# Router products with the hidden tile as the stationary operand

## The chip, the core and the metric

The kernel runs on one core of a Trainium2 chip. The metric is the device time of one execution in microseconds (us). A core has several engines with a queue each: TensorE (PE, matrix products and transpositions; its loads of stationary operands are listed apart as PEld), VectorE (DVE), ScalarE (ACT), GpSimd (POOL), and SyncE (SP), which issues transfers. They wait for each other through semaphores. PE reads from the on-chip memory SBUF and writes to the accumulators in PSUM; DVE and ACT read PSUM.

## What is computed

The kernel is one layer of an encoder, applied to 1024 prompt tokens and 256 sample tokens with 1024 features. The change lies in the router, the first line of the experts' part:

```
x = x + einsum('bte,ed->btd', concat([ya, yb]), w_out)        # output projection
h = rms_norm(x, ffn_norm_w)
# ExpertChoiceMoE(h):
aff = softmax(einsum('nd,de->ne', xt, w_router).astype(float32), axis=-1)   # 16 experts
gates, idx = top_k(aff.T, cap)                                # each expert chooses tokens
ye = per expert: (silu(xe @ wg) * (xe @ wu)) @ wd * gates     # xe = xt[idx]
out = sum of ye at idx
```

All 1280 tokens have a logit for each of 16 experts: h of 1280 x 1024 times w_router of 1024 x 16, in fp32.

## The kernel before

The tokens are cut into TT = 10 tiles of P = 128, and the 1024 features into KT = 8 blocks of 128. Every engine has its program written out by hand, in the order in which its queue works it off; the semaphores stand in the code. Attention comes first, then a stage in which the output projection, the second norm and the router are computed, then the choice of experts, then the 16 experts. The change is in the second of these.

That stage has a loop over t = 0 to 11 on PE, DVE and ACT; iteration t works on the projection of tile t, on h of tile t - 1 and on the softmax of tile t - 2. In iteration t PE does, in this order:

- `wo_half(t, 0)`: 24 projection matmuls (L591 to L593 in `three`), first half of the columns of tile t, into S;
- `logits_turn(t - 2)` (L801): transposes the 16 x 128 logits lTs of tile t - 2 into 128 x 16 in O;
- the turns of h2t of tile t - 1 (L586, eight transpositions in two groups of four into PT), behind a wait for h2_ready;
- `y_turn(t + 1)`: the same for the next tile's attention output yt, which SP loads from HBM; each group of four needs its half of PT emptied (turned_copied);
- `wo_half(t, 1)`: 24 more projection matmuls;
- `router(t - 1)` (L792): eight fp32 products, one per block of features, accumulated in G. The 16 router columns wrt[:, k, :] are the stationary operand and the 128 tokens of h2T[:, k, :] move, so the logits come out turned, experts on partitions;
- `aff_turn(t - 2)` (L807): transposes the softmax of tile t - 2 for the choice of experts.

O and G are the two halves of the PSUM tile OG, and both appear as OG in the trace.

DVE in iteration t adds the residual (x2t, L1502), scales it to h2t (L1512) with the factor rsx that ACT (the square, L1176) and POOL make, copies the turned h from PT to h2T (L1519, two copies, which also free PT), takes the low part of the turned yt (L1481), takes the minimum of the negated logits of tile t - 2 from O (L1526, `lg` and `nmax`), finishes the softmax (L1529, L1531) after ACT's exponential (L1183), copies G to lTs (L1535), and copies the transposed softmax to affT (L1487). The next x2t stands behind that copy in DVE's queue. SP loads the rows xt and yt of tile t + 1 (L536, L539) when x2t of tile t - 1 is made. After the loop DVE chooses the tokens (L1543 onward).

Of the kernel before, what the change touches and what calls it, by code (L numbers as in the profile page):

```python
# [8 lines left out]
F32 = mybir.dt.float32  # L9
# [6 lines left out]
P = 128  # L16
# [4 lines left out]
TT = T // P  # L21
# [6 lines left out]
NE, FF = 16, 2816  # L28
# [148 lines left out]
def build(nc, x_prompt, x_sample, mix_norm_w, w_in, na_rpb, na_norm_w, t5_table, lambda_q1,  # L177
# [26 lines left out]
    K = 1024  # L204
# [3 lines left out]
    def at(name, shape, dt, off):  # L208
        size = int(np.prod(shape[1:])) * (2 if dt == BF16 else 4)
        top[0] = max(top[0], off + size)  # L210
        return nc.alloc_sbuf_tensor_at(name, list(shape), dt, offset=BASE + off)

    def after(name, shape, dt):

        off, size = place[0], int(np.prod(shape[1:])) * (2 if dt == BF16 else 4)
        place[0] += -(-size // 32) * 32
        return at(name, shape, dt, off)
# [41 lines left out]
    identf = after("identf", [P, P], F32)  # L259
# [24 lines left out]
    h2T = at("h2T", [P, KT, P], F32, 120 * K)  # L284
# [6 lines left out]
    wrt = at("wrt", [P, KT, NE], F32, 76 * K)  # L291
    lg = at("lg", [P, 2, NE], F32, 76 * K + 512)
    eg = at("eg", [P, 2, NE], F32, 76 * K + 640)
    zer = at("zer", [P, NE], F32, 76 * K + 768)
# [1 line left out]
    selT = at("selT", [P, TT, NE], BF16, 77 * K)  # L296
    cumT = at("cumT", [P, TT, NE], BF16, 77 * K + 320)
    tri = at("tri", [P, P], BF16, 77 * K + 640)
    lTs = at("lTs", [NE, P], F32, 78 * K + 128)
    one = at("one", [P, P], BF16, 77 * K + 896)  # L300
    g_rest = at("g_rest", [P, TT, NE], F32, 79 * K)
    place[0] = R0
# [38 lines left out]
    O, G = OG[:, 0, :], OG[:, 1, :]  # L341
# [11 lines left out]
    def sem(name):  # L353
        return nc.alloc_semaphore(name)
# [31 lines left out]
    x2_ready, h2_ready, x2_stored, h2_stored = sem("x2_ready"), sem("h2_ready"), sem("x2_stored"), sem("h2_stored")  # L386
    ss2_ready, rs2_ready = sem("ss2_ready"), sem("rs2_ready")
    logits_ready, logits_neg, logits_exp = sem("logits_ready"), sem("logits_neg"), sem("logits_exp")
    lT_copied, logits_turned = sem("lT_copied"), sem("logits_turned")
    aff_ready, affT_ready = sem("aff_ready"), sem("affT_ready")  # L390
    sel_ready, selT_ps, selT_ready, pos_ps = sem("sel_ready"), sem("selT_ps"), sem("selT_ready"), sem("pos_ps")
    ng_ready = sem("ng_ready")
# [61 lines left out]
    with nc.Block() as block:  # L454
# [124 lines left out]
        def _(pe):  # L579

            def turn(f, blocks):

                if f >= 2:
                    pe.wait_ge(turned_copied, f - 1)
                for m, src in enumerate(blocks):
                    mm = pe.transpose(PT[0:src.shape[1], f % 2, m * P:(m + 1) * P], src, identf[:, :])  # L586
                mm.then_inc(turned, 1)
# [177 lines left out]
            def y_turn(t):  # L765
                pe.wait_ge(y_in[t % 2], 32 * (t // 2 + 1))
                for c in range(2):
                    turn(wo_fill["y", t] + c, [yt[t % 2][:, b * P:(b + 1) * P] for b in range(4 * c, 4 * c + 4)])

            def wo_half(t, c):  # L770
                if c == 0:
                    if t == 0:
                        pe.wait_ge(scores_read, 2 * STEPS)
                    if t >= 2:
                        pe.wait_ge(mixed_read, t - 1)
                    pe.wait_ge(turned_copied, wo_fill["y", t] + 2)
                cols = slice(c * 512, (c + 1) * 512)
                for k in range(KT):
                    mm = three(S[:, t % 2, cols], yT_h[:, t % 2, k, :], yT_l[:, t % 2, k, :],
                               wo_h[:, k, cols], wo_l[:, k, cols], k == 0, k == KT - 1)  # L780
                if c == 1:
                    mm.then_inc(mixed_ready, 1)

            def router(t):
                pe.wait_ge(turned_copied, wo_fill["h", t] + 2)
                if t == 0:
                    pe.wait_ge(wrt_in, 32)
                    pe.wait_ge(out_read, STEPS)
                else:
                    pe.wait_ge(lT_copied, t)  # L790
                for k in range(KT):
                    mm = pe.matmul(G[0:NE, 0:P], wrt[:, k, :], h2T[:, k, :],  # L792
                                   start=(k == 0), stop=(k == KT - 1))
                mm.then_inc(logits_ready, 1)

            def logits_turn(t):

                pe.wait_ge(lT_copied, t + 1)
                if t >= 1:
                    pe.wait_ge(affT_ready, t)  # L800
                pe.transpose(O[:, 0:NE], lTs[:, :], identf[0:NE, 0:NE]).then_inc(logits_turned, 1)  # L801

            def aff_turn(t):
                pe.wait_ge(aff_ready, t + 1)
                if t >= 1:
                    pe.wait_ge(affT_ready, t)
                pe.transpose(O[0:NE, 256:256 + P], aff[:, t, :], identf[:, :]).then_inc(selT_ps, 1)  # L807
# [4 lines left out]
            for t in range(TT + 2):  # L812
                if t < TT:
                    wo_half(t, 0)
                if t >= 2:
                    logits_turn(t - 2)
                if 1 <= t <= TT:
                    pe.wait_ge(h2_ready, t)
                    for c in range(2):
                        turn(wo_fill["h", t - 1] + c, [h2t[:, b * P:(b + 1) * P] for b in range(4 * c, 4 * c + 4)])  # L820
                if t + 1 < TT:
                    y_turn(t + 1)
                if t < TT:
                    wo_half(t, 1)
                if 1 <= t <= TT:
                    router(t - 1)
                if t >= 2:
                    aff_turn(t - 2)
# [3 lines left out]
            for t in range(TPR):  # L832
                mm = pe.transpose(S[:, 0, t * 48:(t + 1) * 48], sel[:, t * P:(t + 1) * P], identf[0:48, 0:48])
# [435 lines left out]
        def _(dve):  # L1269
# [142 lines left out]
            for s in range(NAS):  # L1412
                j, t = s // TT, s % TT
# [8 lines left out]
            for n in range(3 * TT):  # L1422
                b, t = n // TT, n % TT
# [36 lines left out]
            for s in range(NAS, STEPS):  # L1460
                j, t = s // TT, s % TT
# [22 lines left out]
            def affT_copy(t):  # L1484
                dve.wait_ge(selT_ps, t + 1)
                r0, c0 = (0, t) if t < TPR else (32, t - TPR)
                dve.tensor_copy(affT[r0:r0 + NE, c0 * P:(c0 + 1) * P],  # L1487
                                O[0:NE, 256:256 + P]).then_inc(affT_ready, 1)
# [5 lines left out]
            for t in range(TT + 2):  # L1494
                u = t - 1
                if 1 <= t <= TT:
                    dve.wait_ge(mixed_ready, t)
                    dve.wait_ge(y_in[u % 2], 32 * (u // 2 + 1))
                    if u >= 1:
                        dve.wait_ge(x2_stored, 16 * u)  # L1500
                        dve.wait_ge(h2_ready, u)
                    own(dve.tensor_tensor(x2t[:, :], S[:, u % 2, :], xt[:, u % 2, :], ALU.add))  # L1502
                    own.wait()
                    dve.sem_inc(mixed_read, 1)
                    dve.sem_inc(x2_ready, 1)
                    dve.wait_ge(rs2_ready, t)
                    if u == 0:
                        dve.wait_ge(wrt_in, 32)
                    if u >= 1:
                        dve.wait_ge(turned, wo_fill["h", u - 1] + 2)  # L1510
                        dve.wait_ge(h2_stored, 16 * u)
                    dve.scalar_tensor_tensor(h2t[:, :], x2t[:, :], rsx[:, TT + u:TT + u + 1], fwb[:, :],  # L1512
                                             ALU.mult, ALU.mult).then_inc(h2_ready, 1)
                    for c in range(2):
                        f = wo_fill["h", u] + c
                        dve.wait_ge(turned, f + 1)
                        if u >= 1 and c == 0:
                            dve.wait_ge(logits_ready, u)
                        dve.tensor_copy(h2T[:, 4 * c:4 * c + 4, :],  # L1519
                                        PT[:, f % 2, :].rearrange("p (k n) -> p k n", k=4)).then_inc(turned_copied, 1)  # L1520
                if t + 1 < TT:
                    y_lows(t + 1)
                if t >= 2:
                    u = t - 2
                    dve.wait_ge(logits_turned, u + 1)
                    dve.tensor_tensor_reduce(lg[:, u % 2, :], O[:, 0:NE], zer[:, :],  # L1526
                                             -1.0, BIG, ALU.add, ALU.min, nmax[:, u:u + 1]).then_inc(logits_neg, 1)
                    dve.wait_ge(logits_exp, u + 1)
                    own(dve.reciprocal(rl1[:, u:u + 1], lsum[:, 0, u, 0:1]))  # L1529
                    own.wait()  # L1530
                    dve.tensor_scalar(aff[:, u, :], eg[:, u % 2, :], rl1[:, u:u + 1], None,  # L1531
                                      ALU.mult).then_inc(aff_ready, 1)
                if 1 <= t <= TT:
                    dve.wait_ge(logits_ready, t)
                    dve.tensor_copy(lTs[:, :], G[0:NE, 0:P]).then_inc(lT_copied, 1)  # L1535
                if t >= 2:
                    affT_copy(t - 2)

# [364 lines left out]
```

## Time and profile before

| | |
|---|---|
| median of 3 runs | 2943.42 us (2942.47 to 2946.52) |
| the profiled execution | 2942.94 us, span of its trace 2941.2 us |
| busy, share of the span | PE 93%, PEld 87%, DVE 67%, ACT 59%, POOL 32% |
| chain that ended last, by engine | PE 85%, DVE 5%, ACT 5%, issue 2%, DMA 2% |
| projection and router stage | from about 744 to 913 us of the span |
| choice of experts | from 912.7 us |

The chain that ended last is followed back from the last instruction, at each step to what released it. "Issue" is time in which an engine waited for nothing that the profile shows. In the lists by line an fp32 product or transposition shows its stationary operand as partitions x columns behind an asterisk (128*16: 128 partitions, 16 columns), then the moving operand. The granted clock is a share of TensorE's full 2.4 GHz; it is granted at one of two levels, 2.4 or 1.2 GHz.

### The profile page before, as it was taken

What the parts mean: (1) busy time and instruction counts of PE and PEld (TensorE: products, weight loads), DVE (VectorE), ACT (ScalarE), POOL (GpSimd) and SP (SyncE); (2) the same over time, 40 slices, a digit from 0 to 9 for tenths busy, and PEclk for the clock granted to TensorE, in tenths of its full rate; (3) what the DMA queues carried; (4) which work ended last, traced back from release to release, by engine and by line L of the source; (5) the groups of instructions that cost most, each with busy time, mean ns of one, the idle gap of its engine ahead of it and who ended that gap; (6) DMA issues with size and microseconds to landing.
All of it is one profiled execution on the core that took longest, in us unless ns stands there. A gap on an engine that the chain in (4) does not pass through costs nothing.

```text
span 2941.2 us, 55066 instructions
## 1 busy us (share of the span) xinstructions
PE 2748.2 (93%) x23414; PEld 2558.5 (87%) x23414; DVE 1961.2 (67%) x2201; ACT 1728.4 (59%) x2605; POOL 935.4 (32%) x695
## 2 busy tenths in 40 slices
PE   4999999998993799999999999999999999999994
PEld 4877798776772699999999999999999999999994
DVE  4332224556337678787787887877878778787784
ACT  3166623556211467676676676766766767667673
POOL 1204210112310234243253442533425334343252
PEclk9999999999996899999999999999999999999997
DMA  6411010102243588898888879888789888888885
GB/s 172 106 36 47 25 52 29 38 31 99 103 162 122 181 310 282 307 317 288 305 295 296 316 268 328 305 296 314 270 307 325 282 302 297 305 317 276 318 289 192
DMA packets 353598, 654.80 MB, mean 223 GB/s; under 512 B 25223, under 2 KB 80647, under 8 KB 352839
## 3 DMA queue, kind: packets, MB, share of 16 engines
q1 hardware_dynamic: 341291, 606.41, 58.5%
q0 software_dynamic: 12064, 44.87, 5.3%
q8 instruction: 187, 3.06, 0.4%
q14 instruction: 56, 0.46, 0.0%
HBM read 615.82 MB, written 39.62 MB: 223 GB/s over the span
## 4 chain that ended last, share of the span: by engine, by line
PE 85%; DVE 5%; ACT 5%; issue 2%; DMA 2%; POOL 1%; SPq 0%; POOLq 0%; DVEq 0%; ACTq 0%
PE S L887 29%; PE OG L887 14%; PE S L890 13%; PE OG L890 7%; PE S L591 3%; PE S L593 3%; PE S L592 3%; PE PT L586 2%; ACT E L1084 2%; PE OG L591 2%; PE OG L593 2%; PE OG L592 2%; PE S L651 1%; DVE E L1387 1%; DMA va_st<-in_w_in_dram 1%
## 5 line engine op out<-in xcount | busy, mean ns | idle before, releaser
L1601 DVE TENSOR_TENSOR wl<-stg,wh 128x2048 bf16<-128x2048 f32 (+1 forms) x544 | 1235.1, 2275 | 347.8 <-ACT wh L1198 347.6
L1198 ACT ACTIVATE wh<-stg 128x2048 fp32r<-128x2048 f32 (+1 forms) x544 | 1011.1, 1862 | 215.4 <-PE S L890 141.2
L1860 POOL TENSOR_TENSOR hx<-hh,hx 128x320 fp32r<-128x320 f32 x176 | 403.5, 2293 | 992.7 <-ACT hx L1242 992.7
L887 PE MATMUL S<-X,wh 128*128 128x320 f32 x3760 | 592.6, 312 | 1.4 <-DVE X L1606 1.2
L887 PEld LDWEIGHTS S<-X,wh 128*128 128x128 f32 x3760 | 556.0, 188 | 3.2 <-DVE X L1606 1.3
L887 PE MATMUL S<-hx,wh 128*128 128x320 f32 x1892 | 320.0, 315 | 0.0
L887 PE MATMUL OG<-X,wh 128*128 128x320 f32 x1872 | 298.9, 312 | 0.0
L890 PE MATMUL S<-Xb,wl 128*128 128x160 bf16 x3760 | 290.1, 233 | 0.0
L887 PEld LDWEIGHTS S<-hx,wh 128*128 128x128 f32 x1892 | 280.0, 188 | 0.9
L887 PEld LDWEIGHTS OG<-X,wh 128*128 128x128 f32 x1872 | 277.1, 188 | 0.8
L890 PEld LDWEIGHTS S<-Xb,wl 128*128 128x128 bf16 x3760 | 258.9, 98 | 12.0
L1084 ACT ACTIVATE E<-E,nmax 128x1024 f32<-128x1024 f32 (+1 forms) x80 | 81.7, 1021 | 154.2 <-DVE nmax L1387 154.2
L1242 ACT ACTIVATE hx<-hh 128x320 fp32r<-128x320 f32 x176 | 82.6, 469 | 143.2 <-DVE hh L1633 143.2
L890 PE MATMUL S<-hb,wl 128*128 128x160 bf16 x1892 | 163.1, 233 | 0.0
L1760 POOL TENSOR_TENSOR ca<-lsum,half 128x20 f32<-128x20 f32 (+3 forms) x10 | 24.1, 2408 | 436.3 <-ACT o_all L1116 278.7
L887 PE MATMUL OG<-hx,wh 128*128 128x320 f32 x924 | 159.8, 315 | 0.0
L890 PE MATMUL OG<-Xb,wl 128*128 128x160 bf16 x1872 | 149.2, 233 | 0.0
L1862 POOL CAST hb<-hx 128x320 bf16<-128x320 f32 x176 | 141.5, 804 | 0.0
L890 PEld LDWEIGHTS S<-hb,wl 128*128 128x128 bf16 x1892 | 128.7, 98 | 14.6
L887 PEld LDWEIGHTS OG<-hx,wh 128*128 128x128 f32 x924 | 137.9, 188 | 0.5
L890 PEld LDWEIGHTS OG<-Xb,wl 128*128 128x128 bf16 x1872 | 129.7, 98 | 6.0
L1214 ACT ACTIVATE glo<-S 128x320 f32<-128x320 f32 x117 | 51.2, 438 | 139.6 <-PE S L890 139.6
(255 smaller groups left out, 4400.3 us busy)
## 6 DMA issues: line engine op xcount, KB each, us to landing
stg<-in_w_gate_dram SPq DMA_DIRECT2D x80, 2048.0 KB, 8.4
stg<-in_w_up_dram SPq DMA_DIRECT2D x80, 2048.0 KB, 10.9
stg<-in_w_down_dram SPq DMA_DIRECT2D x64, 2048.0 KB, 12.0
stg<-in_w_down_dram SPq DMA_DIRECT2D x32, 1536.0 KB, 10.7
stg<-in_w_gate_dram SPq DMA_DIRECT2D x16, 1024.0 KB, 5.3
stg<-in_w_up_dram SPq DMA_DIRECT2D x16, 1024.0 KB, 5.7
w_st<-in_w_in_dram SPq DMA_DIRECT2D x20, 512.0 KB, 3.8
yt<-mixed SPq DMA_DIRECT2D x10, 512.0 KB, 4.5
```

The lines of the kernel that those rows point to most:

```text
L586: mm = pe.transpose(PT[0:src.shape[1], f % 2, m * P:(m + 1) * P], src, identf[:, :])
L591: pe.matmul(out, lhs_h, rhs_h, start=first, stop=False)
L592: pe.matmul(out, lhs_h, rhs_l, start=False, stop=False)
L593: return pe.matmul(out, lhs_l, rhs_h, start=False, stop=last)
L887: pe.matmul(out, w, x, start=first, stop=False, skip_group_check=True)
L890: return pe.matmul(out[:, 0:CT], w, x, start=False, stop=last, skip_group_check=True)
L1084: act.activation(e, e, ACT.Exp, scale=-1.0, bias=nmax[:, col:col + 1], accum_out=lsum[:, j % 2, t, hf:hf + 1]).then_inc(exp_done, 1)
L1198: act.activation(piece_conv(wh, g), piece_stage(g), ACT.Copy).then_inc(rounded, 1)
L1242: act.activation(hx[:, j - 1:j + 1, 0:CT], hh[:, :, :], ACT.Copy).then_inc(hidden_hi, 1)
L1601: dve.tensor_tensor(piece_conv(wl, g), piece_stage(g), piece_conv(wh, g).bitcast(F32), ALU.subtract).then_inc(split, 1)
L1860: pool.tensor_tensor(hx[:, f, CT:2 * CT], hh[:, :, :], hx[:, f, 0:CT].bitcast(F32), ALU.subtract).then_inc(hidden_ready, 1)
L1862: pool.tensor_copy(hb[:, f, :], hx[:, f, 0:CT].bitcast(F32)).then_inc(hidden_b, 1)
```

## The change

In `router` the operands are exchanged: h2T[:, k, :], 128 x 128, is stationary and the 16 columns of wrt[:, k, :] move. The result lies in G as 128 tokens x 16 experts. `logits_turn`, the tile lTs, DVE's copy into it and the semaphores lT_copied and logits_turned are gone. DVE takes the minimum from G, on logits_ready; `router(t)` waits until the minimum of tile t - 1 has been taken (logits_neg).

```
-                    pe.wait_ge(lT_copied, t)
+                    pe.wait_ge(logits_neg, t)
                 for k in range(KT):
-                    mm = pe.matmul(G[0:NE, 0:P], wrt[:, k, :], h2T[:, k, :],
+                    mm = pe.matmul(G[:, 0:NE], h2T[:, k, :], wrt[:, k, :],
                                    start=(k == 0), stop=(k == KT - 1))
                 mm.then_inc(logits_ready, 1)
-
-            def logits_turn(t):
-
-                pe.wait_ge(lT_copied, t + 1)
-                if t >= 1:
-                    pe.wait_ge(affT_ready, t)
-                pe.transpose(O[:, 0:NE], lTs[:, :], identf[0:NE, 0:NE]).then_inc(logits_turned, 1)
...
                 if t < TT:
                     wo_half(t, 0)
-                if t >= 2:
-                    logits_turn(t - 2)
...
                     u = t - 2
-                    dve.wait_ge(logits_turned, u + 1)
-                    dve.tensor_tensor_reduce(lg[:, u % 2, :], O[:, 0:NE], zer[:, :],
+                    dve.wait_ge(logits_ready, u + 1)
+                    dve.tensor_tensor_reduce(lg[:, u % 2, :], G[:, 0:NE], zer[:, :],
                                              -1.0, BIG, ALU.add, ALU.min, nmax[:, u:u + 1]).then_inc(logits_neg, 1)
...
-                if 1 <= t <= TT:
-                    dve.wait_ge(logits_ready, t)
-                    dve.tensor_copy(lTs[:, :], G[0:NE, 0:P]).then_inc(lT_copied, 1)
                 if t >= 2:
                     affT_copy(t - 2)
```

The line numbers of the changed kernel are 1 to 11 lower: the projection is L589 to L591 there, the turns L584, the router L790, the transposition of the softmax L798, the minimum L1515, the copy to affT L1476.

PE in iteration t = 3, between the two halves of the projection, before:

```order
L593 MATMUL S<-wo_h,yT_l 128x512
L801 MATMUL OG<-identf,lTs 128x16 [waits affT_ready,lT_copied]
L586 MATMUL PT<-identf,h2t 128x128 [waits turned_copied,h2_ready]
L586 MATMUL PT<-identf,h2t 128x128 x3
L586 MATMUL PT<-identf,h2t 128x128 [waits turned_copied]
```

and in the changed kernel:

```order
L590 MATMUL S<-wo_l,yT_h 128x512
L591 MATMUL S<-wo_h,yT_l 128x512
L584 MATMUL PT<-identf,h2t 128x128 [waits turned_copied,h2_ready]
L584 MATMUL PT<-identf,h2t 128x128 x3
L584 MATMUL PT<-identf,h2t 128x128 [waits turned_copied]
```

The transposition L801 and its two waits are gone, and the turns of h2t follow the projection matmul.

PE at the end of iteration t = 3, around the router, before:

```order
L592 MATMUL S<-wo_l,yT_h 128x512
L593 MATMUL S<-wo_h,yT_l 128x512
L792 MATMUL OG<-h2T,wrt 16x128 [waits lT_copied,turned_copied]
L792 MATMUL OG<-h2T,wrt 16x128 x7
L807 MATMUL OG<-identf,aff 16x128 [waits affT_ready,aff_ready]
L591 MATMUL S<-wo_h,yT_h 128x512 [waits turned_copied,mixed_read]
```

and in the changed kernel:

```order
L590 MATMUL S<-wo_l,yT_h 128x512
L591 MATMUL S<-wo_h,yT_l 128x512
L790 MATMUL OG<-wrt,h2T 128x16 [waits logits_neg,turned_copied]
L790 MATMUL OG<-wrt,h2T 128x16 x7
L798 MATMUL OG<-identf,aff 16x128 [waits affT_ready,aff_ready]
L589 MATMUL S<-wo_h,yT_h 128x512 [waits turned_copied,mixed_read]
```

The eight products stand in the same place with a result of 128 x 16 in place of 16 x 128, and wait for the minimum in place of the copy.

DVE from the turned yt of iteration t = 2 to the next scaling, before:

```order
L1481 TENSOR_TENSOR yT_l<-PT,yT_h 128x512 [waits turned_hi] x2
L1526 ISA lg,nmax<-OG,zer 128x16 [waits logits_turned]
L1526 ISA nmax 128x1
L1529 RECIPROCAL rl_106<-lsum 128x1 [waits logits_exp]
L1531 TENSOR_SCALAR aff<-eg,rl_106 128x16 [waits dve_own]
L1535 COPY lTs<-OG 16x128 [waits logits_ready]
L1487 COPY affT<-OG 16x128 [waits selT_ps]
L1502 TENSOR_TENSOR x2t<-S,xt 128x1024 [waits x2_stored,h2_ready,y_in0,mixed_ready]
```

and in the changed kernel:

```order
L1470 TENSOR_TENSOR yT_l<-PT,yT_h 128x512 [waits turned_hi] x2
L1515 ISA lg,nmax<-OG,zer 128x16 [waits logits_ready]
L1515 ISA nmax 128x1
L1518 RECIPROCAL rl_106<-lsum 128x1 [waits logits_exp]
L1520 TENSOR_SCALAR aff<-eg,rl_106 128x16 [waits dve_own]
L1476 COPY affT<-OG 16x128 [waits selT_ps]
L1491 TENSOR_TENSOR x2t<-S,xt 128x1024 [waits x2_stored,h2_ready,y_in0,mixed_ready]
```

The copy to lTs is gone; the copy to affT and the next x2t move up by one place.

## Rows read from the trace of the kernel before

**Rows 1.** Busy time by stretch: us, each engine (instructions), clock, DMA share, GB/s.

```profile
780.00:905.00 125.00, 116.99 (x627) 92.66 (x626) 46.72 (x95) 20.29 (x46) 14.74 (x32) 0.99 0.50 188
```

**Rows 2.** Chain of waits in t = 3: start us, us, what.

```profile
794.80 0.23 PE S L593
795.02 0.16 PE OG L801
...
795.81 0.70 DVE h2T L1519
```

**Rows 3.** Timeline, t = 3: start us, us, engine, line, operation, count [idle before].

```profile
793.29 1.28 DVE L1512 SCALAR_TENSOR_TENSOR h2t<-x2t,rsx,fwb 128x1024 f32<-128x1024 f32 x1 [2.29 <-POOL rsx L1701]
...
794.63 0.39 PE L593 MATMUL S<-wo_h,yT_l 128*128 128x512 f32 x1
...
794.95 0.13 PEld L801 LDWEIGHTS OG<-identf,lTs 16*128 16x128 f32 x1 [0.35 <-issue]
```

**Rows 4.** Timeline, t = 1, PE and DVE.

```profile
763.35 0.40 PE L593 MATMUL S<-wo_h,yT_l 128*128 128x512 f32 x1
...
763.59 1.04 PE L586 MATMUL PT<-identf,h2t 128*128 128x128 f32 x8
...
764.23 1.29 DVE L1519 COPY h2T<-PT 128x512 f32<-128x512 f32 x2 [1.06 <-PE PT L586]
```

**Rows 5.** Timeline, t = 4: issue of yt and its first use.

```profile
807.39 0.43 SPq L539 DMA_DIRECT2D yt<-mixed  x1
...
812.39 0.73 PEld L586 LDWEIGHTS PT<-identf,yt 128*128 128x128 f32 x6 [0.65 <-DMA yt<-mixed]
```

**Rows 6.** DMA issues from 806.9 to 813 us: count, KB each, us to landing.

```profile
yt<-mixed SPq DMA_DIRECT2D x1, 512.0 KB, 4.8
```

**Rows 7.** Chain of waits in t = 7.

```profile
854.75 5.08 DMA yt<-mixed
```

**Rows 8.** Timeline, end of t = 2, PE and DVE.

```profile
787.10 0.39 PE L593 MATMUL S<-wo_h,yT_l 128*128 128x512 f32 x1
...
787.42 1.92 PE L792 MATMUL OG<-h2T,wrt 128*16 128x128 f32 x16
...
789.27 0.28 PE L807 MATMUL OG<-identf,aff 128*16 128x128 f32 x1
...
789.59 0.28 DVE L1487 COPY affT<-OG 16x128 f32<-16x128 f32 x1
```

**Rows 9.** Loads by line and form, whole span: count, busy us, mean ns, idle before.

```profile
L694 PEld LDWEIGHTS OG<-V,PTs 128*128 128x128 f32 x544 | 66.5, 198 | 30.4 <-ACT PTs L1095 24.6 <-issue 5.3
...
L792 PEld LDWEIGHTS OG<-h2T,wrt 128*16 128x16 f32 x160 | 15.4, 101 | 6.8 <-issue 3.2 <-DVE h2T L1519 1.2
...
L592 PEld LDWEIGHTS S<-wq_l,hT_h 128*128 128x128 f32 x80 | 15.4, 192 | 0.0
...
L862 PEld LDWEIGHTS PT<-identf,xes 32*128 32x128 f32 x128 | 12.9, 139 | 11.4 <-issue 11.4
```

**Rows 10.** Timeline, PE in the v projection.

```profile
442.37 0.28 PE L592 MATMUL S<-wq_l,hT_h 128*128 128x128 f32 x1
442.48 0.27 PE L593 MATMUL S<-wq_h,hT_l 128*128 128x128 f32 x1
```

**Rows 11.** Timeline, loads of two small transposes among the experts.

```profile
2755.31 0.20 PEld L862 LDWEIGHTS PT<-identf,xes 32*128 32x128 f32 x2 [0.17 <-issue]
```

**Rows 12.** Timeline, DVE in t = 2.

```profile
783.35 0.16 DVE L1526 CUSTOM_DVE_ANT_0 lg<-OG,zer 128x16 f32<-128x16 f32 x1
```

**Rows 13.** Timeline, t = 10 and 11, PE and DVE.

```profile
906.26 0.08 DVE L1526 DVE_READ_ACCUMULATOR2_ANT nmax<- 128x1 f32 x1
...
906.31 3.60 PE L792 MATMUL OG<-h2T,wrt 128*16 128x128 f32 x16 [0.78 <-DVE h2T L1519]
...
909.83 0.28 PE L807 MATMUL OG<-identf,aff 128*16 128x128 f32 x1
...
910.92 0.17 DVE L1526 CUSTOM_DVE_ANT_0 lg<-OG,zer 128x16 f32<-128x16 f32 x1 [0.39 <-PE OG L801]
```

More of the change, by code:

```diff
@@ L298, in build @@
     tri = at("tri", [P, P], BF16, 77 * K + 640)
-    lTs = at("lTs", [NE, P], F32, 78 * K + 128)
     one = at("one", [P, P], BF16, 77 * K + 896)
@@ L388, in build @@
     logits_ready, logits_neg, logits_exp = sem("logits_ready"), sem("logits_neg"), sem("logits_exp")
-    lT_copied, logits_turned = sem("lT_copied"), sem("logits_turned")
     aff_ready, affT_ready = sem("aff_ready"), sem("affT_ready")
```

## The prediction

> **What bounds the kernel now.** The page first: its chain that ended last is mostly lines of TensorE (PE). The change touches only the stretch in which the output projection and the router are computed, from about 744 to 913 us. So I looked at the busy time there: from 780 to 905 us PE is busy for 117 of 125 us, at a granted clock of 0.99, with DVE busy for 47 us [rows 1]. PE sets the pace, and what leaves PE's stream there is worth its time; what leaves DVE is worth something only where PE waits for DVE. The chain of waits around t = 3 shows such a place [rows 2]: a projection matmul (0.23 us in the chain), the turn of the logits (L801), the turns of h, then DVE's first copy of h2T. The reader is to see that L801 is in that chain, and that PE waits for DVE's copy behind it.
>
> The stage has iterations t = 0 to 11, one per token tile and two to empty it, and I count by t. L801 stands on PE's stream in t = 2 to 9, in t = 10 beside DVE's work, and in t = 11 in the last chain ahead of the choice of experts.
>
> **Part 1: the logits turn leaves PE (t = 2 to 9).** In t = 3 the last projection matmul starts at 794.63, the load for L801 at 794.95 with 0.35 us of idle on the load side, h2t is ready at 793.29 + 1.28 = 794.57 [rows 3], and DVE begins its first copy of h2T at 795.81 [rows 2]: 1.18 us after the last projection matmul. In t = 1 the kernel has no logits turn yet, and there the same distance is 764.23 - 763.35 = 0.88 us, with the first turn of h 0.24 us behind the last projection matmul [rows 4]. So a tile without the turn is 1.18 - 0.88 = 0.30 us shorter up to that copy. That is more than L801's own place in the chain (0.16 us), because a stationary tile of another shape isn't loaded ahead: the 0.32 us between 794.63 and 794.95 are 0.09 us longer than the 0.23 us of a projection matmul.
>
> What is late next? Two things. h2t is done at 794.57, before the last projection matmul starts, so its turn can begin in its place, with next to nothing to spare. The second is the transfer of the next yt rows, which PE turns behind the copy. In t = 4 it is issued at 807.39 and takes 4.8 us, so it is there at 812.19; PE begins its load at 812.39 [rows 5, 6], so only 0.2 us can be had. In t = 7 PE waits for it already (5.08 us in the chain, from its issue at 854.75 [rows 7]), so nothing can be had. The same three rows leave 0.4 us or more in t = 2, 3, 5, 6 and 8, five tiles; t = 9 has no yt left to turn. The transfers are issued when x2t is made, which the change doesn't move within an iteration. Sum: 6 x 0.30 + 0.2 + 0 = 2.0 us off. Bounds: 0.09 + 0 in every tile, if the transfers or h2t come out later (8 x 0.09 = 0.7 us), and 8 x 0.30 = 2.4 us.
>
> **Part 2: the router matmuls with operands exchanged.** Before, 16 columns of the router are stationary and 128 columns of h move; each fp32 product stands in the trace as two records, 16 per tile. They take 1.92 us, the last 0.28 of it, so (1.92 - 0.28) / 15 = 0.109 us from start to start [rows 8]. After, 128 columns are loaded and 16 move. No row shows an fp32 product of two records with few moving columns, so I bound it. A load of 16 fp32 columns takes 101 ns and one of 128 columns 198 ns [rows 9]. The nearest row for the pace is the v projection, where 128 x 128 loads of nearly the same length (192 ns [rows 9]) feed matmuls of only 128 moving columns: they start at 442.37 and 442.48, 0.11 us apart [rows 10], where the projection matmuls with four times as many moving columns stand 0.23 us apart. So there the load sets the pace, at 0.111 us over many of them. I take 0.111 us: 16 x (0.111 - 0.109) = +0.03 us per tile. On the other side the entry gap of 0.32 us ahead of the router (787.10 to 787.42 [rows 8]) has 0.09 us too many, of the kind that Part 1 found at a change of shape; a load of 128 x 128 needs none. Together -0.06 us per tile, in nine tiles at full clock -0.5 us.
>
> Lower bound: two transposes with loads of 128 columns and 32 moving columns have their loads done within 0.20 us, one of them 0.139 us, so 0.06 to 0.07 us apart [rows 9, 11]; at 0.065 us a tile would lose 16 x 0.044 = 0.7 us. These are transposes of one record each, and their load is shorter than the one wanted here (0.139 against 0.198 us). Upper bound: a load that nothing hides, 0.198 us each, 16 x 0.089 = +1.4 us per tile. The v projection's row is nearest, having the load's length and a moving side that is already shorter than the load.
>
> The Trainium skill (TensorE: Matmul & The Clock Gate, section "LDWEIGHTS (loading the stationary operand)") says that a load's time goes with the number of stationary columns and not with the contraction rows, about columns / 1.2 in ns. That speaks against the change: by it the fewer moving columns are paid back in full by the longer loads. By its figure a load is 107 ns, and 16 of them would make a tile 16 x 0.002 = 0.03 us shorter instead of 0.03 us longer, an estimate from that page. The load rows agree with its direction (101 ns for 16 columns, 198 for 128).
>
> **Part 3: DVE.** Ten copies to lTs of 0.28 us leave. Until now the copy of affT starts at 789.59, where PE's transposition for it ends at 789.27 + 0.28 = 789.55 [rows 8]: it can't start more than 0.04 us sooner, and x2t, the square, the scale and h2t hang on it. So the copy's removal is worth nothing in the steady iterations; PE's transposition covers it. Without that cover it would be up to 0.28 us a tile.
>
> **Part 4: the new wait.** The router of tile t may overwrite G only when the minimum of tile t - 1 has been taken from it; it waited for the copy to lTs before. Behind the router in PE's queue stand the transposition of aff and the next half projection, and DVE's affT copy waits for the former. In t = 2 the minimum starts at 783.35 [rows 12] and the router at 787.42: 4 us to spare, and it is free. Only in t = 10, where no projection lies between, it is close: the minimum is done at 906.26 + 0.08 = 906.34, while the router started at 906.31 [rows 13]: about +0.1 us with the signal's way.
>
> **Part 5: the end of the stage.** Beside this chain nothing on PE or DVE is left to do. The last router, in t = 10, starts at 906.31 and takes 3.60 us where it took 1.92 in t = 2: TensorE is at the lower of its two clock levels there (1.2 instead of 2.4 GHz), about 0.225 us a record. Loads of 128 columns should keep that pace. Then come the copy to lTs, affT, L801 and the minimum at 910.92. After the change the transposition ends at 909.83 + 0.28 = 910.11 [rows 13], affT is copied, and the minimum follows 0.2 to 0.3 us behind the copy's start, at about 910.4: 0.5 us off.
>
> No DMA and no queue of SP, POOL or ACT changes its order.
>
> **Sum.** -2.0 - 0.5 + 0.1 - 0.5 = -2.9 us. The profiled execution took 2942.94 us (span 2941.2, so 1.7 us lie around it); 2942.94 - 2.9 = 2940.0. It was 0.5 us under the median of 2943.42, so against the median I forecast 2940.5 us, 0.1% less. What follows, the choice of experts on DVE and then PE-bound experts, should only move forward. A measurement of this kernel can tell about 0.2% (5.9 us) from no change; I expect less.
>
> **The rivals.**
> 1. The gain of Part 1 is taken by the yt transfers or by h2t. For it: t = 7 waits already, t = 4 has 0.2 us, h2t almost none. Then Part 1 is 0.7 us: -0.7 - 0.5 + 0.1 - 0.5 = -1.6, 2941.8 us. Chance 0.20.
> 2. The load is no limit and the short moving side wins. At 0.065 us a record nine tiles lose 0.7 us each (6.3), the tile at half clock twice that (1.4), in place of Part 2's 0.5: -2.4 - 7.7 = -10.1, 2933.3 us. For it: the transposes. Against it: the v projection, where half as much moving work as the load needs has left the load's pace. Chance 0.08.
> 3. Slower: a moving side of 16 columns is too short to hide a load, so that load and product follow each other. At 0.198 us a record it is +1.4 in nine tiles and twice that in the last: 12.6 + 2.8 - 2.4 = +13.0, 2956.4 us. It makes the kernel slower than before when the pace is worse than 0.109 + 2.4 / (16 x 11) = 0.123 us, and by over 0.2% beyond about 0.156 us. Against it: the v projection again, where loads overlap. Chance 0.08.
> 4. It doesn't do what it says, because the new wait binds. 4 us in every steady tile speak against it: under 0.01.
>
> **How the numbers follow.** The forecast, -2.9, has 0.64; rival 1 0.20; rivals 2 and 3 0.08 each. The forecast and rival 1 hold 0.84 and reach, with Part 1's bounds and paces of about 0.09 to 0.115 us, from 2937 to 2942.5; the three runs of before lie 4 us apart, so I give 2936.5 to 2944.5. Faster by over 0.2% (under 2937.5): rival 2 and the lower edge of the forecast, 0.13. Slower by over 0.2%: most of rival 3, 0.06. Within: 0.81.
>
> **What would show it.** Right: the router's loads are 128 columns at about 0.2 us and 0.11 us apart; nothing stands between the last projection matmul and the turns of h, and the copy of h2T begins 0.9 us behind that matmul; PE waits for yt in t = 4 and t = 7; from the last router's end to the minimum about 0.5 us. Wrong: router records at 0.07 or at 0.2 us, or an idle PE ahead of the turns for h2t.

## The result, and the profile after

The changed kernel takes 2940.68 us (median of 20 runs, 2937.82 to 2946.20) against 2945.85 us before (20 runs, 2941.40 to 2952.55): a ratio of 0.9986, with a 95% interval from 0.9980 to 0.9992. By this ratio it is 4.1 us less, between 2.4 and 5.9; the two medians lie 5.2 us apart. It lies within 0.2%, as forecast. The middle is more than the 2.9 us of the sum, but the interval holds those too. The profiled execution took 2938.20 us, with this page:

```profile
span 2936.5 us, 55027 instructions
...
PE 2742.8 (93%) x23404; PEld 2562.0 (87%) x23404; DVE 1959.7 (67%) x2191; ACT 1728.4 (59%) x2605; POOL 935.0 (32%) x695
```

PE has ten records less and is busy 5.4 us less; its loads are busy 3.5 us more. The stretch of [rows 1], by the same view (columns as there):

```profile
780.00:905.00 125.00, 115.92 (x631) 98.48 (x629) 45.37 (x90) 20.61 (x48) 14.75 (x32) 0.96 0.50 185
```

PE still sets the pace. The load of the router in the list by line and form, which answers to L792 in [rows 9]:

```profile
L790 PEld LDWEIGHTS OG<-wrt,h2T 128*128 128x128 f32 x160 | 20.9, 205 | 2.0 <-DVE h2T L1508 1.3
```

It has doubled, from 101 to 205 ns. The timeline of the changed kernel from the end of t = 2 to the turns of t = 3 answers to [rows 8] and [rows 3]:

```profile
785.79 0.39 PE L591 MATMUL S<-wo_h,yT_l 128*128 128x512 f32 x1
...
786.02 1.85 PE L790 MATMUL OG<-wrt,h2T 128*128 128x16 f32 x16
...
787.72 0.27 PE L798 MATMUL OG<-identf,aff 128*16 128x128 f32 x1
...
788.03 0.28 DVE L1476 COPY affT<-OG 16x128 f32<-16x128 f32 x1 [4.91 <-PE OG L798]
...
791.73 1.28 DVE L1501 SCALAR_TENSOR_TENSOR h2t<-x2t,rsx,fwb 128x1024 f32<-128x1024 f32 x1 [2.29 <-POOL rsx L1687]
...
793.07 0.39 PE L591 MATMUL S<-wo_h,yT_l 128*128 128x512 f32 x1
...
793.30 1.03 PE L584 MATMUL PT<-identf,h2t 128*128 128x128 f32 x8
...
793.94 1.29 DVE L1508 COPY h2T<-PT 128x512 f32<-128x512 f32 x2 [0.93 <-PE PT L584]
...
794.88 1.09 PE L584 MATMUL PT<-identf,yt 128*128 128x128 f32 x8 [0.55 <-DMA yt<-mixed]
```

Four distances and the period can be read off:

| distance in an iteration, us | before | after |
|---|---|---|
| last projection matmul to first copy of h2T | 1.18 | 0.87 |
| copy of h2T to first turn of yt | 0.84; in t = 7: 0.91 | 0.84; in t = 3, 6, 7: 0.94, 0.94, 1.03 |
| last projection matmul to router | 0.32 | 0.23 |
| router to transposition of the softmax | 1.85 | 1.70 |
| period (one such transposition to the next, t = 3 to 8) | 15.78 to 15.81 | 15.23 to 15.35 |

The wait for yt in t = 3 stands in the chain of waits of the changed kernel too:

```profile
790.04 4.80 DMA yt<-mixed
```

The end of the stage, t = 10 and 11, answers to [rows 13]:

```profile
901.02 0.09 DVE L1515 DVE_READ_ACCUMULATOR2_ANT nmax<- 128x1 f32 x1
...
901.25 3.57 PE L790 MATMUL OG<-wrt,h2T 128*128 128x16 f32 x16 [0.97 <-DVE nmax L1515]
...
904.66 0.37 PE L798 MATMUL OG<-identf,aff 128*16 128x128 f32 x1
...
905.07 0.28 DVE L1476 COPY affT<-OG 16x128 f32<-16x128 f32 x1 [3.06 <-PE OG L798]
905.39 0.17 DVE L1515 CUSTOM_DVE_ANT_0 lg<-OG,zer 128x16 f32<-128x16 f32 x1
...
907.25 1.22 DVE L1529 MAX8 m<-affT 48x8 f32<-48x1024 f32 x1
```

The router waits for the minimum here (0.97 us of idle end with nmax), and the new minimum starts 4.14 us after the router, where it was 4.61.

For the experiments I measure the **stage length**, from the first copy of h2T in t = 1 to the first step of the choice of experts (MAX8). It was 912.69 - 764.23 = 148.46 us before and is 907.25 - 763.47 = 143.78 us now, 4.68 us less; the span is 4.7 us less. Times of single runs can't carry such sizes: the first score product of the attention starts at 144.72 us before, 144.63 us after, and 149.76 and 149.03 us in two of the experiments (E1 and E7), whose code is the same up to there.

### The profile page after: what moved, and what is told of

Its sections match the earlier page's. It is cut to its first block, busy times and chain, and to the rows that moved or that the text cites. A ratio compares the mean times of both kernels' runs of the same rounds, so it can differ in the third digit from the quotient of the medians.

```text
span 2936.5 us, 55027 instructions
## 1 busy us (share of the span) xinstructions
PE 2742.8 (93%) x23404; PEld 2562.0 (87%) x23404; DVE 1959.7 (67%) x2191; ACT 1728.4 (59%) x2605; POOL 935.0 (32%) x695
## 4 chain that ended last, share of the span: by engine, by line
PE 84%; DVE 5%; ACT 5%; DMA 3%; issue 2%; POOL 0%; SPq 0%; POOLq 0%; DVEq 0%; ACTq 0%
PE S L876 29%; PE OG L876 14%; PE S L879 13%; PE OG L879 7%; PE S L589 3%; PE S L591 3%; PE S L590 3%; PE PT L584 2%; ACT E L1073 2%; PE OG L589 2%; PE OG L591 2%; PE OG L590 2%; DMA va_st<-in_w_in_dram 1%; PE S L649 1%; DVE E L1376 1%
## 5 line engine op out<-in xcount | busy, mean ns | idle before, releaser
L1231 ACT ACTIVATE hx<-hh 128x320 fp32r<-128x320 f32 x176 | 82.6, 469 | 143.6 <-DVE hh L1619 143.6
```

The source lines that it names most:

```text
L1231: act.activation(hx[:, j - 1:j + 1, 0:CT], hh[:, :, :], ACT.Copy).then_inc(hidden_hi, 1)
```

## The experiments

All are changes to the changed kernel, read from their profiles; for the last there is a ratio of times too.

| kernel | stage length, us | against the changed kernel |
|---|---|---|
| changed kernel | 143.78 | |
| E1, turn's shape put back | 146.04 | +2.26 |
| E2, square shape in its place | 144.15 | +0.37 |
| E3, router twice | 163.37 | +19.59 |
| E4, 64 columns move | 144.09 | +0.31 |
| E5, 128 columns move | 144.66 | +0.88 |
| E6, copy put back | 143.80 | +0.02 |
| E7, yt first | 143.64 | -0.14 |
| E8, turns of yt behind the projection | 138.52 | -5.26 |

**E1 and E2: is it the turn, or its shape?** Each puts one PE instruction in the old turn's place, with a wait that was met long before; E1 has the line marked E1, E2 the one marked E2:

```diff
                 if t < TT:
                     wo_half(t, 0)
+                if 2 <= t < TT:
+                    if t >= 3:
+                        pe.wait_ge(affT_ready, t - 2)
+                    pe.transpose(O[:, 0:NE], identf[0:NE, :], identf[0:NE, 0:NE])                         # E1
+                    pe.matmul(O[:, 0:NE], wo_h[:, 0, 0:P], wo_h[:, 0, 0:NE], start=True, stop=True)       # E2
```

> The changed kernel with a transposition of the old turn's shape (16 x 128 stationary, 16 moving columns, a wait long met) put back between the two halves of the projection in t = 2 to 9; its result is not used. Theory (the turn costs its place and what the change of shape keeps from being loaded ahead): the distance from the last projection matmul to the first copy of h2T goes from 0.87 back to 1.18 us, the period of an iteration from 15.24 to about 15.55, and the waits for yt in t = 3, 6 and 7 vanish. Rival (the turn costs only its own 16 columns and one load): 0.93 to 0.98 us, period up by at most 0.11.

> The changed kernel with one matmul of the neighbours' shape (128 x 128 stationary, 16 moving columns, the same wait) in the place of the old turn in t = 2 to 9; its result is not used. Theory (the shape is what costs): a load of 128 x 128 is made ahead, so the distance from the last projection matmul to the copy of h2T is 0.87 + 0.11 = 0.98 us. Rival (any instruction with a wait in this place costs 0.3 us): 1.18 us.

The timeline of E1 in t = 3, PE and DVE (L809 is the added instruction):

```profile
798.93 0.39 PE L591 MATMUL S<-wo_h,yT_l 128*128 128x512 f32 x1
799.25 0.23 PE L809 MATMUL OG<-identf 16*128 16x16 f32 x1
799.41 1.09 PE L584 MATMUL PT<-identf,h2t 128*128 128x128 f32 x8
...
800.10 1.29 DVE L1512 COPY h2T<-PT 128x512 f32<-128x512 f32 x2 [1.23 <-PE PT L584]
```

and that of E2:

```profile
792.49 0.39 PE L591 MATMUL S<-wo_h,yT_l 128*128 128x512 f32 x1
792.71 0.17 PE L809 MATMUL OG<-wo_h 128*128 128x16 f32 x1
792.74 1.07 PE L584 MATMUL PT<-identf,h2t 128*128 128x128 f32 x8
...
793.41 1.29 DVE L1512 COPY h2T<-PT 128x512 f32<-128x512 f32 x2 [0.98 <-PE PT L584]
```

The distance to the copy is 1.17 us in E1, all of the old one, and 0.92 us in E2. E1's period is 15.53 to 15.55 us, and PE waits for yt nowhere. So a transposition with a 16 x 128 stationary tile between two of 128 x 128 costs 0.30 us, a product with a square one 0.05 to 0.06, with the same place, wait and moving columns. E2's rival (any instruction costs 0.3) falls. E2 was cheaper than the 0.11 that I expected: the added matmul's load begins at 792.49, with the last projection matmul, and the first turn of h follows the matmul by 0.03 us. E1 and E2 differ in more than the shape, as E1's instruction is an fp32 transposition and E2's a product of the projection's operands. Two rows speak for the shape: the turns of h2t, fp32 transpositions with 128 x 128 tiles, follow the projection by 0.23 us (793.07 to 793.30), as another projection matmul would, while the old router, products with 128 x 16 tiles, followed it by 0.32. If that holds for E1, about four fifths of the turn's price was its shape; no run with a square transposition in this place shows it.

**E3: what sets the router's pace?** The eight products are done twice, the second time over the first:

```diff
-                for k in range(KT):
-                    mm = pe.matmul(G[:, 0:NE], h2T[:, k, :], wrt[:, k, :],
-                                   start=(k == 0), stop=(k == KT - 1))
+                for r in range(2):
+                    for k in range(KT):
+                        mm = pe.matmul(G[:, 0:NE], h2T[:, k, :], wrt[:, k, :],
+                                       start=(k == 0), stop=(k == KT - 1))
```

> The changed kernel with the router's eight products done twice, the second time over the first. Theory (the load of 128 fp32 columns sets the pace, 0.106 us a record): from the first router record to the transposition of the softmax 1.70 + 16 x 0.106 = 3.40 us, and the period up by 1.70. Rival 2 of the prediction (0.065 us a record once gaps are taken out): up by 1.04. Rival 3 (loads not hidden, 0.2 us): up by 3.2.

The router and its follower in E3, one iteration:

```profile
805.71 3.64 PE L791 MATMUL OG<-wrt,h2T 128*128 128x16 f32 x32
809.20 0.27 PE L799 MATMUL OG<-identf,aff 128*16 128x128 f32 x1
```

From router to transposition it is 3.49 us where one pass took 1.70; the period rose from 15.24 to between 17.01 and 17.03. So 16 more records cost 1.79 us: 0.112 us each, the pace of the v projection [rows 10]. Rivals 2 and 3 of the prediction, 0.065 and 0.198 us, are both out. The Trainium skill (TensorE: Matmul & The Clock Gate, section "LDWEIGHTS (loading the stationary operand)") makes such a load 107 ns; the measured step is 5 ns longer. I expected 3.40 us, 0.09 less than measured: my 0.106 us was the mean of the 15 steps of one pass, and the first of these is much shorter than the rest (below). So the pace became a little worse than the 0.109 us of before, and yet a pass is 0.15 us shorter up to the transposition.

**E4 and E5: where is a pass shorter?** More columns move, of which only the first 16 are the block's router columns; what the rest gives is not used. wrt is made longer for this, with zeros behind it; of the edits only the lines of the product are shown.

```diff
-                    mm = pe.matmul(G[:, 0:NE], h2T[:, k, :], wrt[:, k, :],
+                    mm = pe.matmul(G[:, 0:64], h2T[:, k, :], wrt[:, k:k + 4, :].rearrange("p k e -> p (k e)"),     # E4
+                    mm = pe.matmul(G[:, 0:128], h2T[:, k, :], wrt[:, k:k + 8, :].rearrange("p k e -> p (k e)"),    # E5
```

> The changed kernel with 64 moving columns in the router's products, 16 of the router and 48 that are not used. Theory (pace set by the load; the gap behind the last record follows that record's streaming): the pace stays at 0.106 us, and from the first record to the transposition of the softmax it is 1.70 + 48 x 2 / 2.4 ns = 1.74 us. Rival (the load for the softmax's transposition is made ahead because its forerunner is 128 x 128): 1.70 us, unchanged. Rival (the moving side sets the pace): 1.70 + 16 x 0.04 = 2.3 us.

> The changed kernel with 128 moving columns in the router's products, 16 of the router and 112 that are not used: load and moving side are both as long as the longer one of before. Theory: the pace is 0.106 to 0.118 us (the products of the attention with 128 columns on both sides had 0.118), and the last record streams 0.093 us longer, so from the first record to the transposition of the softmax it is 1.79 to 1.97 us, the 1.85 us of before within. Rival (the gap behind the router was a matter of the stationary shape alone): 1.70 to 1.72 us.

The router and its follower in E4, one iteration:

```profile
792.10 1.89 PE L792 MATMUL OG<-wrt,h2T 128*128 128x64 f32 x16
793.83 0.27 PE L800 MATMUL OG<-identf,aff 128*16 128x128 f32 x1
```

and in E5:

```profile
786.06 1.95 PE L792 MATMUL OG<-wrt,h2T 128*128 128x128 f32 x16
787.84 0.27 PE L800 MATMUL OG<-identf,aff 128*16 128x128 f32 x1
```

From router to transposition it is 1.70 us with 16 columns, 1.73 with 64, and 1.78 with 128. Where in the pass the time goes, the starts of single records tell. In the rows below, for the pass of t = 2, x2 begins with the second record of the router, and x1 is its last one. The changed kernel, whose first record starts at 786.02 and whose transposition of the softmax at 787.72:

```profile
786.04 0.38 PE L790 MATMUL OG<-wrt,h2T 128*128 128x16 f32 x2
...
787.61 0.26 PE L790 MATMUL OG<-wrt,h2T 128*128 128x16 f32 x1
...
787.61 0.17 PEld L798 LDWEIGHTS OG<-identf,aff 128*16 128x16 f32 x1
```

the kernel before (787.42 and 789.27 [rows 8]):

```profile
787.54 0.38 PE L792 MATMUL OG<-h2T,wrt 128*16 128x128 f32 x2
...
789.07 0.27 PE L792 MATMUL OG<-h2T,wrt 128*16 128x128 f32 x1
...
789.27 0.09 PEld L807 LDWEIGHTS OG<-identf,aff 128*16 128x16 f32 x1 [0.21 <-issue]
```

and E5 (786.06 and 787.84):

```profile
786.16 0.39 PE L792 MATMUL OG<-wrt,h2T 128*128 128x128 f32 x2
...
787.73 0.28 PE L792 MATMUL OG<-wrt,h2T 128*128 128x128 f32 x1
...
787.73 0.09 PEld L800 LDWEIGHTS OG<-identf,aff 128*16 128x16 f32 x1
```

The same starts, to the ns:

| from start to start, us | before | changed | E4 | E5 |
|---|---|---|---|---|
| first record to second | 0.120 | 0.025 | 0.055 | 0.108 |
| second to last, 14 steps, each | 0.109 | 0.112 | 0.112 | 0.112 |
| last record to the softmax's transposition | 0.203 | 0.111 | 0.112 | 0.111 |
| sum | 1.85 | 1.70 | 1.73 | 1.78 |

The moving side shows in the first step alone. By an estimate from the 0.109 us for 128 columns of before, 0.85 ns a column, 64 columns stream for 0.054 us and 128 for 0.109, and that is the first step of E4 and E5 (for 16 it would be 0.014, and 0.025 is measured). The 14 steps behind it are the same with 16, 64 and 128 moving columns, so the moving side doesn't set the pace; with the loads of 128 columns it is that of the v projection. The narrow moving side is worth 0.08 us once per tile, at the start of the pass and not at its end, where my theories of E4 and E5 had it: for E4 the number came out (1.74 expected), the place didn't, and E5 lies a little under the range that I gave. Why the first step alone is free of the pace of the loads is not shown.

E5, with as many moving columns as before, is still 0.07 us shorter than the 1.85 us of before, and its end makes that up: 0.111 us in place of 0.203. Before, the load for the softmax's transposition began together with the transposition, 0.20 us behind the last record; now it begins with the last record, 0.11 us ahead of the transposition. So at the end the rival had the right place, though its number (1.70 in both) missed the first step. What differs there between before and E5 is the router's stationary tile, 128 x 128 in place of 128 x 16, and with it the partitions that it writes. It was no change of shape that cost the gap: before, the loads on both sides of it were 128 x 16. In all, a pass is 0.09 us shorter in its first step, 0.035 us longer in the next 14, and 0.09 us shorter at its end. Why a load of 128 x 16 has no gap behind the router's 128 x 128 in E5, but had 0.09 us behind the projection's 128 x 128 before (the old entry), stays open.

In both E4 and E5, x2t of t = 7 started 0.25 us late ("issue" stands ahead of it), which no other profile has; I have no cause for it. It and the waits for yt are in their stage lengths, so these don't measure the moving side alone.

**E6: DVE's copy put back.**

```diff
+                if 1 <= t <= TT:
+                    dve.wait_ge(logits_ready, t)
+                    dve.tensor_copy(lTs[:, :], G[:, 0:NE])
                 if t >= 2:
                     affT_copy(t - 2)
```

> The changed kernel with a copy of G put back on DVE, in the old copy's place behind the wait for the router; its result is not used. Theory (the copy lies beside PE's transposition of the softmax): the copy to affT starts at most 0.1 us later, and the period stays within 15.24 to 15.30. Rival (the copy was on the path): the period is longer by the whole copy, 0.2 us or more.

PE and DVE at the end of an iteration in E6:

```profile
791.89 0.27 PE L799 MATMUL OG<-identf,aff 128*16 128x128 f32 x1
...
792.08 0.17 DVE L1525 COPY lTs<-OG 128x16 f32<-128x16 f32 x1 [4.78 <-PE OG L791]
792.20 0.28 DVE L1477 COPY affT<-OG 16x128 f32<-16x128 f32 x1
```

and in the kernel before:

```profile
789.38 0.28 DVE L1535 COPY lTs<-OG 16x128 f32<-16x128 f32 x1 [4.96 <-PE OG L792]
```

The copy lies beside PE's transposition of the softmax. The copy to affT starts 0.31 us behind that transposition's start with it (791.89 to 792.20) and without it (787.72 to 788.03); the periods stay (15.24 or 15.25 where PE doesn't wait for yt), and the stage is 0.02 us longer. E6's copy is shorter than the old one, 0.17 us for 0.28, but with the old one the copy to affT came 0.32 us behind the transposition (789.27 to 789.59 [rows 8]). The copy was free.

**E7: what the yt transfer takes back.** SP issues yt ahead of xt, and xt has its own semaphore, for which only x2t waits (of the edit, SP's lines):

```diff
-                sp.dma_start(xt[:, t % 2, :], x_rows(t)).then_inc(y_in[t % 2], 16)
                 if t % 4 == 0:
                     sp.wait_ge(y_rest_stored[t // 4], 16)
                 sp.dma_start(yt[t % 2][:, :], y_d[t * P:(t + 1) * P, :]).then_inc(y_in[t % 2], 16)
+                sp.dma_start(xt[:, t % 2, :], x_rows(t)).then_inc(xt_in[t % 2], 16)
```

> The changed kernel with the yt rows issued ahead of the xt rows on SP, and a semaphore of its own for xt. Theory (the transfer of yt takes back part of the turn's gain in t = 3, 6 and 7): from the copy of h2T to PE's first turn of yt it is 0.84 us in every iteration, all periods are 15.24, and the stage is 0.3 us shorter. Rival (the extra 0.1 us there are not the transfer): 0.94 to 1.03 us stay in some iterations.

In t = 7, where the changed kernel waits longest, E7 has on PE:

```profile
858.63 1.03 PE L585 MATMUL PT<-identf,h2t 128*128 128x128 f32 x8
860.10 1.16 PE L585 MATMUL PT<-identf,yt 128*128 128x128 f32 x8 [0.44 <-DVE h2T L1509]
```

Its distance from copy to turn is 0.84 us here as in all others, and all periods are 15.23 to 15.25. yt lands 0.85 us or more ahead of its first turn there, where in t = 3, 6 and 7 of the changed kernel it lands 0.04 us ahead. So the transfer is what delayed PE's turns by 0.1, 0.1 and 0.2 us in t = 3, 6 and 7. Which iterations wait changes from run to run: with the same order of issue, E2 waits in t = 3 and 4, and E6 in t = 3 and 7. The stage is only 0.14 us shorter, less than the 0.3 that I expected: the periods of t = 3, 6 and 7 in the changed kernel were only 0.03, 0.04 and 0.11 us above 15.24, since behind a longer wait the turns themselves run closer together (0.85 us from the first turn to the projection, in place of 0.92).

**E8: PE's idle time between the turns.** E7's change, and the turns of yt go behind the second half of the projection; DVE and ACT do the softmax of t - 2 ahead of yt's halves (of the edit, PE's lines).

```diff
-                if t + 1 < TT:
-                    y_turn(t + 1)
                 if t < TT:
                     wo_half(t, 1)
+                if t + 1 < TT:
+                    y_turn(t + 1)
                 if 1 <= t <= TT:
                     router(t - 1)
```

> The changed kernel with the yt rows first, and the turns of yt moved behind the second half of the projection, ahead of the router (on DVE and ACT the softmax's minimum and exponential go ahead of yt's halves). Theory (PE idles about 0.6 us an iteration between the turns, waiting for the copies of h2T): the first matmul of the second half follows the turns of h directly, the halves of yt are made beside the router's 1.7 us, and the period falls from 15.24 to about 14.65: 4 to 5 us less than the changed kernel, 0.3% less than before. Rival (the halves of yt come too late for the next projection): PE waits ahead of it, and the period stays at 15.0 to 15.3.

PE in E8 from the end of one half to the next iteration:

```profile
790.82 0.39 PE L592 MATMUL S<-wo_h,yT_l 128*128 128x512 f32 x1
791.05 1.03 PE L585 MATMUL PT<-identf,h2t 128*128 128x128 f32 x8
791.84 0.48 PE L590 MATMUL S<-wo_h,yT_h 128*128 128x512 f32 x1
...
797.38 1.04 PE L585 MATMUL PT<-identf,yt 128*128 128x128 f32 x8
798.26 1.86 PE L791 MATMUL OG<-wrt,h2T 128*128 128x16 f32 x16
799.96 0.27 PE L799 MATMUL OG<-identf,aff 128*16 128x128 f32 x1
800.09 0.47 PE L590 MATMUL S<-wo_h,yT_h 128*128 128x512 f32 x1
```

The second half follows the turns of h, and the router those of yt, without the waits of before; the period is 14.57 to 14.63 us. A little of the rival is left: the next half starts 0.13 us behind the softmax's transposition, where it was 0.03 in the changed kernel, and DVE ends the low part of yt, for which it waits, only at 799.26 + 0.68 = 799.94:

```profile
799.26 0.68 DVE L1471 TENSOR_TENSOR yT_l<-PT,yT_h 128x512 fp32r<-128x512 f32 x1
```

E8 takes 0.9969 of the time before (0.9957 to 0.9981; 2935.67 against 2945.02 us). It is the fastest kernel here: its stage is 5.3 us shorter than the changed kernel's and 9.9 us shorter than that of before.

## Why the prediction was right, and where its sum was off

The forecast (0.1% less, no difference that a measurement of a few runs tells) and the range hold; with 20 runs of each the interval lies below 1. Its terms, read from the two traces:

| term | forecast, us | measured, us |
|---|---|---|
| Part 1, the turn leaves PE, less the waits for yt | -2.0 | -2.3 |
| Part 2, the router's products | -0.5 | -2.2 |
| Part 3, DVE's copies | 0 | 0 |
| Parts 4 and 5, end of the stage | -0.4 | -0.2 |
| sum | -2.9 | -4.7 |

- **Part 1** was right in its mechanism and nearly in size. 0.31 us went in each of eight iterations (2.5), and the waits for yt gave back 0.2 in all (E7), which makes 2.3. Which iterations they struck was not right: t = 4 didn't wait, since its transfer took 4.4 us and not 4.8, and t = 3 and 6 did. h2t was just in time in every iteration (793.01, for a last projection matmul at 793.07). E1 shows that the turn cost all of the 0.30 us; that its shape was the most of it is argued from E2 and the rows beside it. The reason given, that a tile of another shape isn't loaded ahead, is no rule: in E5 the softmax's 128 x 16 load is, behind tiles of 128 x 128. E7 shows that the transfer took its part.
- **Part 2 was mis-sized.** The pace was right: 0.112 us a record (E3) for the 0.111 taken from the v projection. The entry was right: 0.09 us less in nine iterations. The step that failed is that it took 16 steps at the pace of the loads and set the end of the router at no change. The first step takes 0.025 us in place of 0.120, and the softmax's transposition follows the last record by 0.11 us and not by 0.20, so that router to transposition fell from 1.85 to 1.70 us in spite of the slower pace; with the entry that is 0.24 us a tile, where the prediction had 0.06. E4 and E5 show that the first step goes with the moving columns and the end doesn't. [rows 8] show a gap at the old exit (1.85 against 16 x 0.109 = 1.74); that place was not taken into the sum.
- **Part 3** was right by E6.
- **Part 4** was right: the wait costs nothing in t = 2 to 9, and in t = 10 the router starts 0.92 us after DVE's second copy of h2T (900.33) where it was 0.75 (905.56), 0.17 us for the 0.1 forecast.
- **Part 5**: the minimum follows the router's start 0.47 us sooner, for 0.5 forecast. From there to the choice of experts it took 1.86 us for 1.77, which the prediction didn't have. The end's sum is -0.47 + 0.17 + 0.09 = -0.2. The 0.09 is the last transposition of the softmax, 0.28 us before and 0.38 after:

```profile
912.06 0.28 PE L807 MATMUL OG<-identf,aff 128*16 128x128 f32 x1 [1.18 <-DVE aff L1531]
...
906.52 0.38 PE L798 MATMUL OG<-identf,aff 128*16 128x128 f32 x1 [1.49 <-DVE aff L1520]
```

- The granted clock around that transposition is 1.00 before (910 to 913 us) and 0.50 after (904.5 to 907.2). In E5, whose router moves 128 columns as before, it is back at 1.00 too behind the last router (905.6 to 908.5); in all profiles with 16 or 64 moving columns it stays at 0.50. That it hangs on the moving columns is suggested by this and not shown.
- The measured terms make up the 4.7 us of the stage length. The ratio of times gives 4.1, with 2.4 to 5.9. That the median of 2940.68 us meets the forecast 2940.5 is luck: the forecast was taken off a median of three runs, 2943.42, and with 20 runs the kernel before stands at 2945.85.
- Of the **rivals**, the first (transfer or h2t take Part 1's gain) happened in three iterations and for less than a tenth of the gain. The second and third are settled by E3, and the fourth by the timeline: in the full iterations DVE takes the minimum about 4 us ahead of the router.

## What to carry to other kernels

When stationary and moving operand are exchanged, take the pace from a row whose load has the new length, whatever it multiplies. Then look at the edges of the group, ahead of it, at its first step and behind it: here three steps there, about 0.09 us shorter each, were the exchange's whole gain, while its pace got slightly worse. A small transposition between square tiles is dearer than its own time (0.30 us for a record that stands in the chain with 0.16), so it pays to do without it altogether. Where PE waits for a copy between two such groups, an order that puts other work into the wait can be worth as much: E8's took another 5.3 us.

## What was not expected of the hardware

- The same load of 128 x 16 for the softmax's transposition begins with the last record ahead of it where that one's tile is 128 x 128, and 0.20 us behind it where it is 128 x 16 too: from that record to the transposition it is 0.20 us before, and 0.11 in E5 with the same moving columns.
- In a pass of products with 128 x 128 loads the number of moving columns (16, 64, 128) shows in the first step alone (0.025, 0.055, 0.108 us); all others take 0.112.
- Identical code ahead of the stage differs by several us from run to run: the first score product starts between 143.6 (E2) and 151.1 us (E4) in the profiles here. That is more than the whole effect, and the stage length is free of it.
